# A gated conformer and state-space block on eight cores: G2 taken from the tables on GpSimd and ScalarE, the last output tile's end in smaller steps on two engines, z units between the output transposes

## The chip, the cores and the metric

The kernel runs on the 8 cores of one Trainium2 chip. Each core computes one batch row of the input (2048 tokens by 2048 channels) and needs nothing from another core. The metric is the time of one execution on the device, in microseconds (us), of the slowest core. Engines are named as the profile names them: PE (TensorE, matmuls and transposes), DVE (VectorE), ACT (ScalarE), POOL (GpSimd) and SP (SyncE, which here only issues transfers).

## The reference

One layer, cut to what matters (h is the input with 16 meta tokens ahead of it):

```python
xn = rmsnorm(h, norm_g)
v_c, g_c, z_c, u_s, z_s, gl_c, gl_s = split(xn @ w_in)
y_c = silu(layernorm(causal_conv(v_c * sigmoid(g_c), dw_w) + dw_b)) * silu(z_c)
lam_bar = exp(lam * step)                      # 64 groups, 64 complex states each
bu = einsum(b_bar, u_s)                        # b_bar from lam_bar, lam and b_mat
states = scan(lam_bar, bu)                     # s_t = lam_bar * s_(t-1) + bu_t
y_s = real(einsum(c_mat, states)) + d_skip * u_s
y_s = gelu(y_s);  y_s = y_s * sigmoid(y_s @ w_glu + b_glu) * silu(z_s)
merged = sigmoid(gl_c + b) * (y_c @ w_conv) + sigmoid(gl_s + b) * (y_s @ w_ssm)
out = rmsnorm(h + merged @ w_out, final_g)[16:]
```

## The kernel before

The matmul operands are bf16, the sums float32. A small recording layer (`Sched`) keeps for each engine a list of instructions in the order in which the Python code calls it, and works out the waits from the buffers that each one reads and writes. So an engine does its work strictly in the order of the code, and DMA queues (SP's and POOL's) do too. The stages follow one another on PE:

1. **Start** (0 to about 160 us). `consts()` builds small masks: POOL writes an iota row, DVE turns it into a mask. All these rows share one buffer (`SMPb`), so each POOL row waits until DVE has read the one before, and DVE waits for the next row. Then come the 17 input tiles (16 of x, and "m", the meta tokens): `norm(i)` squares and sums on ACT, takes a reciprocal on DVE (`rst`) and scales on DVE (`xs`); `trans(i)` transposes on PE into `xm`; `uproj(i, nb)` multiplies by one of the two halves of the weights `wu`. Tile i+3 of x goes into the same slot (`xt`, three of them) as tile i, so its load is issued when `norm(i)` has read that slot. The four loads of the first half of `wu` are issued by POOL at the start.
2. **State space** (about 160 to 500 us). 16 rounds q of four groups, with four steps st each. A step is `chain(g)` on DVE (`pq` = the matmul's result times the table `cs`, `zz`, the scan `ss`, `dd`), with PE working through `pump(1)` (half of a gate matmul unit, 8 matmuls of 512 columns, which need nothing of the scan), the next group's `vmm`, and preparations for the next round: `tab_a/b/c` (the table `cs`), `prep_wt`, `prep_wv`, `prep_g1`, `prep_g2`, `prep_m7`, `prep_t`, `ugt`. `ymm(q, par)` multiplies the scan's results with `TT`, `G1` and `G2`. G1 comes from two products of the tables `lw` and `bct` and their difference, three DVE instructions of 512 columns. G2 is G1 with its halves of 64 partitions exchanged and one sign turned: before, a matmul of G1 with the constant `PERM` into a PSUM bank, and a copy by ACT. The preparations and `ymm` share two PSUM banks in turn (`misc()`, banks 6 and 7): whoever takes a bank waits until the one before last has been read. `pump` halves that are left over at the end of the stage run there, so PE's work is the same whenever it is done.
3. **Gates, convolution, layer norm** (500 to 936 us), not touched.
4. **Output transposes and z units** (936 to about 1067 us). `yc_tr(b, h)` transposes the normalised convolution back (8 transposes of 128x128 into one of four PSUM banks), ACT applies silu with scale and bias into `YC[b]`. Before, the eight b's follow one another, with `fillg(1)` (one unit of the earlier z phase, while there are any) after each; then `zc_phase()` runs z units i = 8 to 15, four of 16 matmuls each (`z_unit`), which multiply into `YC[i - 8]`.
5. **Merge and output projection** (to the end). Output tile t is four `o_unit(t, n)` of 16 matmuls, DVE adds the input (`h`), ACT squares and sums, and the final norm scales and sends it. The last tile (`o_last`) does it in four pieces of 512 columns: four squares, a reduce, a square root, a reciprocal, four scalings on DVE, each followed by its transfer.

Since PE has the most to do, the code places the others' work around PE's order: a wait on PE is lost time, a wait elsewhere is lost only when PE comes to need what is late.

## Time and profile before

| what | us |
|---|---|
| three timed runs: median (lowest, highest) | 1682.09 (1681.53, 1707.98) |
| the profiled execution: its own time | 1683.64 |
| its span on the slowest core (core 2), first to last instruction | 1682.1 |
| spans of the eight cores | 1675.6 to 1682.1 |
| PE busy | 1625.8 (97%) |
| DVE, ACT, POOL busy | 729.9, 515.0, 62.6 |
| mean granted TensorE clock of core 2 | 0.993 |

All rows below are of core 2. The timeline gives instructions in order of time, neighbours of one kind merged, with the idle time before them and what ended it. Adding up busy time says little here, since PE is busy nearly throughout; one looks for the stretches in which it is not, and asks who ends each.

### The profile page before, as it was taken

To read this page: it belongs to the slowest core of one execution; us is meant where nothing else is said; L and a number is where in the kernel's file an instruction comes from. 1 tells how busy PE (TensorE), PEld (TensorE's weight loads), DVE (VectorE), ACT (ScalarE), POOL (GpSimd) and SP (SyncE) were. 2 spreads that over 40 slices of the span, in tenths; PEclk is the share of its full clock that TensorE was granted. 3 is DMA by queue.
4 is the path that set the end of the run, shared out by engine and by line. 5 is a ranking of instruction groups with operands and counts; after the bars stand their busy time and mean duration, and the time that the engine had idled before them with its cause. 6 is when DMAs were issued, how large, how long until landed. Compare 5 with 4: busy or idle time off the path is not lost.

```text
span 1682.1 us, 23373 instructions; the slowest of 8 cores (1675.6 to 1682.1 us)
## 1 busy us (share of the span) xinstructions
PE 1625.8 (97%) x9088; PEld 796.6 (47%) x9262; DVE 729.9 (43%) x1124; ACT 515.0 (31%) x751; POOL 62.6 (4%) x133
## 2 busy tenths in 40 slices
PE   5899999999999999999999999999999999999998
PEld 3444555555554444455554444444444444444443
DVE  4572788878840003565625211111112347543333
ACT  4663577777742110013322511111111000021111
POOL 1000000000000001000000000000000000000000
PEclk9999999999999999999999999999999999999999
DMA  9822132322349224982232203022221435454443
GB/s 220 235 67 50 30 85 57 74 66 57 76 87 177 50 39 55 113 116 37 51 70 38 51 13 63 0 38 38 39 38 38 150 118 193 164 164 150 150 154 122
DMA packets 33470, 148.61 MB, mean 88 GB/s; under 512 B 3969, under 2 KB 7169, under 8 KB 24193
## 3 DMA queue, kind: packets, MB, share of 16 engines
q0 software_dynamic: 13456, 58.20, 22.1%
q1 hardware_dynamic: 19906, 88.91, 15.4%
q8 instruction: 75, 1.23, 0.3%
q14 instruction: 33, 0.27, 0.1%
HBM read 178.03 MB, written 40.89 MB: 130 GB/s over the span
## 4 chain that ended last, share of the span: by engine, by line
PE 89%; ACT 4%; DVE 3%; issue 2%; DMA 1%; POOL 0%; DVEq 0%; ACTq 0%; POOLq 0%; SPq 0%
PE ps L257 87%; PE ps L276 2%; ACT cs L229 1%; DVE xs L245 1%; DMA xt<-x 1%; ACT xs L231 1%; ACT L229 1%; ACT yc L229 0%; DVE pt L235 0%; ACT wv L229 0%; ACT gst L229 0%; ACT tt L229 0%; PE ps L260 0%; DVE h L245 0%; DVE smp L235 0%
## 5 line engine op out<-in xcount | busy, mean ns | idle before, releaser
L257 PE MATMUL ps<-xm,wr 128*128 128x512 bf16 x1236 | 289.2, 379 | 3.7 <-ACT gst L229 1.6
L257 PE MATMUL ps<-wb,xm 128*128 128x512 bf16 x998 | 222.6, 381 | 1.8 <-issue 0.6
L257 PE MATMUL ps<-xm,zr 128*128 128x512 bf16 x1000 | 221.1, 379 | 1.3
L257 PE MATMUL ps<-wo,m 128*128 128x512 bf16 x1004 | 220.1, 379 | 1.1
L257 PEld LDWEIGHTS ps<-xm,wr 128*128 128x128 bf16 x1280 | 119.8, 98 | 129.5 <-issue 4.9
L257 PE MATMUL ps<-xm,gr 128*128 128x512 bf16 x752 | 168.7, 379 | 0.8
L257 PEld LDWEIGHTS ps<-wo,m 128*128 128x128 bf16 x1024 | 100.2, 98 | 120.8
L257 PEld LDWEIGHTS ps<-xm,zr 128*128 128x128 bf16 x1024 | 99.7, 98 | 118.2
L257 PEld LDWEIGHTS ps<-wb,xm 128*128 128x128 bf16 x1024 | 99.7, 98 | 118.3 <-issue 2.2
L231 ACT ACTIVATE jk<-h 128x2048 bf16<-128x2048 f32 (+1 forms) x19 | 31.2, 1641 | 324.8 <-DVE h L245 324.8
L257 PE MATMUL ps<-wu,xm 128*128 128x512 bf16 x496 | 117.9, 393 | 9.1 <-ACT wv L229 2.4
L245 DVE SCALAR_TENSOR_TENSOR ma<-tmp,ps 128x512 f32<-128x512 bf16 x48 | 33.0, 687 | 197.0 <-PE ps L257 197.0
L257 PEld LDWEIGHTS ps<-xm,gr 128*128 128x128 bf16 x768 | 75.1, 98 | 90.6
L229 ACT ACTIVATE tmp<-ps,bgh 128x512 bf16<-128x512 f32 x48 | 33.0, 687 | 212.3 <-PE ps L257 212.3
L229 ACT ACTIVATE tmp<-ps 128x512 bf16<-128x512 f32 x64 | 38.2, 597 | 173.0 <-PE ps L257 173.0
L245 DVE SCALAR_TENSOR_TENSOR h<-ps,x 128x512 f32<-128x512 f32 x64 | 43.7, 689 | 99.2 <-PE ps L257 83.3
L257 PEld LDWEIGHTS ps<-wu,xm 128*128 128x128 bf16 x512 | 50.6, 101 | 69.1 <-issue 17.2
L229 ACT ACTIVATE gst<-ps,bgh 128x512 bf16<-128x512 f32 x80 | 54.7, 683 | 81.8 <-PE ps L257 70.2
L257 PE MATMUL ps<-ys,mv 128*128 128x512 bf16 x314 | 68.9, 379 | 0.3
L257 PE MATMUL ps<-yc,mv 128*128 128x512 bf16 x313 | 68.9, 379 | 0.4
L235 DVE TENSOR_TENSOR yc<-yc,tmp 128x512 bf16<-128x512 bf16 x32 | 13.6, 425 | 107.5 <-ACT tmp L229 107.5
L245 DVE SCALAR_TENSOR_TENSOR vm<-vm,ps 16x128 bf16<-16x128 bf16 x8 | 2.3, 283 | 130.0 <-PE ps L260 129.4
(171 smaller groups left out, 1706.5 us busy)
## 6 DMA issues: line engine op xcount, KB each, us to landing
xt<-x SPq DMA_DIRECT2D x16, 1024.0 KB, 9.5
x<-x SPq DMA_DIRECT2D x16, 1024.0 KB, 6.9
out<-h SPq DMA_DIRECT2D x15, 1024.0 KB, 4.8
wr<-wm POOLq DMA_DIRECT2D x20, 512.0 KB, 6.9
gscr<-gst SPq DMA_DIRECT2D x20, 512.0 KB, 6.7
gr<-gscr SPq DMA_DIRECT2D x20, 512.0 KB, 3.6
wob<-wo POOLq DMA_DIRECT2D x8, 1024.0 KB, 23.3
zr<-wm POOLq DMA_DIRECT2D x16, 512.0 KB, 5.6
```

What stands on the lines that cost most here:

```text
L229: return S.op("act", lambda e: e.activation(out=out_, in_=in_, func=func, bias=bias, scale=scale), r, w, a)
L231: return S.op("act", lambda e: e.activation(out=out_, in_=in_, func=func, bias=bias, scale=scale, accum_out=accum), r, w, a)
L235: return S.op(eng, lambda e: e.tensor_tensor(out=out_, in0=in0, in1=in1, op=op), r, w, a)
L245: return S.op("dve", lambda e: e.scalar_tensor_tensor(out=out_, in0=in0, scalar=scalar, in1=in1, op0=op0, op1=op1), r, w, a)
L257: return S.op("pe", lambda e: e.matmul(out_, lhsT, rhs, start=start, stop=stop), r, w, signal=signal)
L276: return S.op("pe", lambda e: e.transpose(out_, in_, idn), r, w, signal=signal)
```

## The change

Four edits. (a) `PERM` and its matmul go. `prep_g2a(q)` computes G2's values from the tables on POOL: for each half of the groups two products and a sum, six instructions of 256 columns a round, float32; `prep_g2` becomes one ACT copy from `MP` with a sign per partition (`NSG`). `prep_g2a(q + 1)` stands behind `prep_g1(q + 1)` in step 2. (b) The iota rows of `consts()` get places of their own (`IOS`), and stand together on POOL. (c) `zc_phase` is cut up: z units 8 to 14 stand between the output transposes, one (four units of 16 matmuls) after each b from 1 on. (d) `o_last`: the last 512 columns are two matmul groups of 256, the gain is multiplied in before the sum is known, the sums of all but the last 256 columns are gathered while PE still works (`reduce`, `ts`), the last sum enters the square root with them as its bias, and the scaling is shared by ACT (pieces 0 and 1) and DVE (pieces 3 and 2).

```diff
-        PERM, PERMb = const("perm", [128, 128], BF16)
+        NSG, NSGb = const("nsg", [128, 1], F32)
...
+        IOS = T("ios", [128, 1024], F32, D0 + 94208)
+        ioff = [0]
+
+        def scratch(n):
+            o = ioff[0]
+            ioff[0] += n
+            assert ioff[0] <= 1024
+            return IOS.ap[:, o:o + n], IOS.buf(4 * o, 4 * o + 4 * n)
...
+            vb, vbb = scratch(16)
+            v16, v16b = scratch(16)
+            v8, v8b = scratch(8)
+            vp, vpb = scratch(1)
+            vs = [scratch(128) for _ in range(3)]
+            w2, w2b = scratch(16)
+            iota(vb, [[-1, 16]], -112, 1, vbb)
+            iota(v16.bitcast(I32), [[-1, 16]], 16, 1, v16b)
+            iota(v8.bitcast(I32), [[-1, 8]], 8, 1, v8b)
+            iota(vp, [[0, 1]], 0, 1, vpb)
+            for par in range(2):
+                iota(vs[par][0], [[1, 8], [0, 16]], 8 * par, 0, vs[par][1])
+            iota(vs[2][0], [[1, 16], [0, 8]], 0, 0, vs[2][1])
+            v32, v32b = scratch(1)
+            iota(v32.bitcast(I32), [[0, 1]], 0, 1, v32b)
+            ts(v32.bitcast(I32), v32.bitcast(I32), 31, None, ALU.bitwise_and, r=(v32b,), w=(v32b,))
+            cp("dve", PM32.ap, v32.bitcast(I32), r=(v32b,), w=(PM32b,))
...
-            v = io[:, 0:128]
-            iota(v, [[1, 128]], 0, -1, SMPb)
-            v2 = io[:, 128:256]
-            ts(v2, v, 64.0, None, ALU.is_equal, r=(SMPb,), w=(SMPb,))
-            stt(PERM.ap, v, -64.0, v2, ALU.is_equal, ALU.subtract, r=(SMPb,), w=(PERMb,))
-            iota(io[:, 0:16], [[-1, 16]], -112, 1, SMPb)
-            ts(MK7.ap, io[:, 0:16], 0.0, None, ALU.is_equal, r=(SMPb,), w=(MK7b,))
...
+            ts(MK7.ap, vb, 0.0, None, ALU.is_equal, r=(vbb,), w=(MK7b,))
+            ts(vp, vp, 64.0, None, ALU.is_lt, r=(vpb,), w=(vpb,))
+            for n, vi, vib, dst, db in ((16, v16, v16b, MK16, MK16b), (8, v8, v8b, MK8, MK8b)):
+                ts(vi.bitcast(I32), vi.bitcast(I32), n - 1, None, ALU.bitwise_and, r=(vib,), w=(vib,))
+                cp("dve", w2[:, 0:n], vi.bitcast(I32), r=(vib,), w=(w2b,))
+                ts(dst.ap, w2[:, 0:n], 0.0, None, ALU.is_equal, r=(w2b,), w=(db,))
+            ts(SGN.ap, vp, 2.0, -1.0, ALU.mult, ALU.add, r=(vpb,), w=(SGNb,))
+            ts(NSG.ap, SGN.ap, -1.0, None, ALU.mult, r=(SGNb,), w=(NSGb,))
...
             for par in range(2):
-                iota(v, [[1, 8], [0, 16]], 8 * par, 0, SMPb)
-                ts(SEL8.ap[:, par, :], v, PM32.ap, None, ALU.is_equal, r=(SMPb, PM32b), a=(SEL8b,))
-            iota(v, [[1, 16], [0, 8]], 0, 0, SMPb)
-            ts(SEL16.ap, v, PM32.ap, None, ALU.is_equal, r=(SMPb, PM32b), w=(SEL16b,))
+                ts(SEL8.ap[:, par, :], vs[par][0], PM32.ap, None, ALU.is_equal, r=(vs[par][1], PM32b), a=(SEL8b,))
+            ts(SEL16.ap, vs[2][0], PM32.ap, None, ALU.is_equal, r=(vs[2][1], PM32b), w=(SEL16b,))
...
+        MP = T("mp", [128, 4, 8, 16], F32, D0 + 65600)
+        MPb = [MP.buf(0, 1024), MP.buf(1024, 2048)]
+        MQ = [T("mq0", [128, 2, 8, 16], F32, D0 + 96800), T("mq1", [128, 2, 8, 16], F32, LWOFF + 8224)]
+        MQb = [t.buf() for t in MQ]
+
+        def prep_g2a(q):
+            for h in range(2):
+                g = slice(2 * h, 2 * h + 2)
+                tt(MP.ap[:, g], lwv(2, q)[:, g], bcv(3, q)[:, g], ALU.mult, r=(LWb, BCTb[q % 4]), w=(MPb[h],),
+                   eng="pool")
+                tt(MQ[h].ap, lwv(3, q)[:, g], bcv(2, q)[:, g], ALU.mult, r=(LWb, BCTb[q % 4]), w=(MQb[h],),
+                   eng="pool")
+                tt(MP.ap[:, g], MP.ap[:, g], MQ[h].ap, ALU.add, r=(MQb[h],), w=(MPb[h],), eng="pool")
+
         def prep_g2(q):
-            s = q % 2
-            bk = misc()
-            mm(ps[bk], PERM.ap, G1[s].ap.rearrange("p g t h -> p (g t h)"), True, True, r=(PERMb, G1b[s]),
-               w=(PB[bk],), signal=True)
-            act(G2[s].ap.rearrange("p g t h -> p (g t h)"), ps[bk], AF.Copy, r=(PB[bk],), w=(G2b[s],))
+            act(G2[q % 2].ap.rearrange("p g t h -> p (g t h)"), MP.ap.rearrange("p g t h -> p (g t h)"), AF.Copy,
+                scale=NSG.ap, r=tuple(MPb) + (NSGb,), w=(G2b[q % 2],))
...
@@ -916,6 +939,7 @@
                 if st == 2 and nx:
                     ugt(q + 1)
                     prep_g1(q + 1)
+                    prep_g2a(q + 1)
...
-        for b in range(8):
-            hs = [yc_tr(b, h) for h in range(2)]
-            for h, (pT, bk) in enumerate(hs):
-                act(YC.ap[:, b, h * 1024:(h + 1) * 1024], pT, AF.Silu, bias=PRM.ap[:, PR_LNB + b:PR_LNB + b + 1],
-                    scale=PRM.ap[:, PR_LNG + b:PR_LNG + b + 1], r=(PB[bk], PRMb),
-                    w=(YCB[b][2 * h], YCB[b][2 * h + 1]))
-            fillg(1)
-        for _ in gen:
-            pass
...
-        def zc_phase():
-            for i in range(8, 16):
-                for n in range(4):
-                    z_unit(i, n, YC, YCB)
...
+
+        def zc_m(i):
+            for n in range(4):
+                z_unit(i, n, YC, YCB)
...
+
+        for b in range(8):
+            hs = [yc_tr(b, h) for h in range(2)]
+            for h, (pT, bk) in enumerate(hs):
+                act(YC.ap[:, b, h * 1024:(h + 1) * 1024], pT, AF.Silu, bias=PRM.ap[:, PR_LNB + b:PR_LNB + b + 1],
+                    scale=PRM.ap[:, PR_LNG + b:PR_LNG + b + 1], r=(PB[bk], PRMb),
+                    w=(YCB[b][2 * h], YCB[b][2 * h + 1]))
+            fillg(1)
+            if b > 0:
+                zc_m(7 + b)
+        for _ in gen:
+            pass
+        zc_m(15)
...
-            for n in range(4):
+            S4 = [Buf() for _ in range(5)]
+            for n in range(3):
                 o_unit(t, n)
                 sl = slice(n * 512, (n + 1) * 512)
-                act(JK.ap[:, sl], h[:, sl], AF.Square, accum=q4[:, n:n + 1], r=(H5b[s][n],), a=(JKb, STF[t]))
-            S.op("dve", lambda e: e.tensor_reduce(out=q, in_=q4, axis=mybir.AxisListType.X, op=ALU.add),
-                 r=(STF[t],), w=(STF[t],))
-            act(q, q, AF.Sqrt, bias=NORM_EPS, scale=1.0 / D, r=(STF[t],), w=(STF[t],))
-            recip(rr, q, r=(STF[t],), w=(STF[t],))
-            for n in range(4):
+                act(JK.ap[:, sl], h[:, sl], AF.Square, accum=q4[:, n:n + 1], r=(H5b[s][n],), a=(JKb,), w=(S4[n],))
+                tt(h[:, sl], h[:, sl], FG.ap[:, sl], ALU.mult, r=(FGb,), w=(H5b[s][n],))
+            for i in range(2):
+                bk = nb8()
+                sl = slice(1536 + 256 * i, 1792 + 256 * i)
+                for k in range(16):
+                    l_, lb = mt(k, t)
+                    mm(ps[bk][:, 0:256], l_, WO[3].ap[:, k, 256 * i:256 * i + 256], k == 0, k == 15,
+                       r=(lb, WOb[3][k // 8]), w=(PB[bk],), signal=(k == 15))
+                stt(h[:, sl], ps[bk][:, 0:256], 0.5, X5[s].ap[:, sl], ALU.mult, ALU.add, r=(PB[bk], X5b[s]),
+                    w=(HL[i],))
+                act(JK.ap[:, sl], h[:, sl], AF.Square, accum=q4[:, 3 + i:4 + i], r=(HL[i],), a=(JKb,), w=(S4[3 + i],))
+                if i == 0:
+                    S.op("dve", lambda e: e.tensor_reduce(out=q, in_=q4[:, 0:4], axis=mybir.AxisListType.X,
+                                                          op=ALU.add), r=tuple(S4[0:4]), w=(STF[t],))
+                    ts(q, q, 1.0 / D, NORM_EPS, ALU.mult, ALU.add, r=(STF[t],), w=(STF[t],))
+            act(q4[:, 4:5], q4[:, 4:5], AF.Sqrt, bias=q, scale=1.0 / D, r=(STF[t],), w=(S4[4],))
+            recip(rr, q4[:, 4:5], r=(S4[4],), w=(STF[t],))
+            sl = slice(1536, 2048)
+            stt(h[:, sl], h[:, sl], rr, FG.ap[:, sl], ALU.mult, ALU.mult, r=(STF[t], FGb), w=tuple(HL))
+            for n in (0, 2, 1):
                 sl = slice(n * 512, (n + 1) * 512)
-                stt(h[:, sl], h[:, sl], rr, FG.ap[:, sl], ALU.mult, ALU.mult, r=(STF[t], FGb), w=(H5b[s][n],))
-                final.append(dma("sp", out_t[t][:, sl], h[:, sl], dsrc(), r=(H5b[s][n],)))
+                if n < 2:
+                    act(h[:, sl], h[:, sl], AF.Copy, scale=rr, r=(STF[t],), w=(H5b[s][n],))
+                else:
+                    ts(h[:, sl], h[:, sl], rr, None, ALU.mult, r=(STF[t],), w=(H5b[s][n],))
+            for n in (0, 3, 2, 1):
+                sl = slice(n * 512, (n + 1) * 512)
+                final.append(dma("sp", out_t[t][:, sl], h[:, sl], dsrc(), r=tuple(HL) if n == 3 else (H5b[s][n],)))
 
```

What moves, in three places. First POOL's list at the start, before: `smp` is the one shared scratch, `iot` and `jj` are tables, the last row loads the second half of `wu`.

```order
L473 IOTA iot_45 128x258
L473 IOTA jj_61 128x8 x2
L479 MEMSET hpi_65 128x1
L473 IOTA smp_85 128x128
L473 IOTA smp_85 128x16 x2
L473 IOTA smp_85 128x8
L473 IOTA smp_85 128x1 x2
L473 IOTA smp_85 128x128 x3
L279 DMA wu_34_76<-wu 128x2048 x4
```

And now, from the same place on:

```order
L366 IOTA ios_86 128x16 x2
L366 IOTA ios_86 128x8
L366 IOTA ios_86 128x1
L366 IOTA ios_86 128x128 x3
L366 IOTA ios_86 128x1
L366 IOTA iot_45 128x258
L366 IOTA jj_61 128x8 x2
L504 MEMSET hpi_65 128x1
```

The mask rows moved ahead of the tables, each has its own place, and the row for `PERM` is gone.

Second, PE in the state-space stage, from one `vmm` (`ug,wv`) to the next in steps 0 and 1 of a round, before (`wr` are gate matmuls, `wt` the transposes of `prep_wv`, `g,perm` the exchange, `cm,wt` the matmuls of `prep_m7`):

```order
L257 MATMUL ps<-ug_63_105,wv_68_110 128x258 x2
L257 MATMUL ps<-xm_67,wr_47_89 128x512 x8
L276 MATMUL ps<-idp_43,wt_72_114 128x128 x4
L257 MATMUL ps<-g_66_108,perm_44 128x512
L257 MATMUL ps<-xm_67,wr_47_89 128x512 x8
L257 MATMUL ps<-ug_63_105,wv_68_110 128x258 x2
L257 MATMUL ps<-cm_77_119,wt_72_114 128x16 x4
```

On POOL, which had only loads there, one round is now:

```order
L279 DMA wr_48_90<-wm 128x2048
L235 TENSOR_TENSOR mp_134<-lw_66,bct_84_126 128x256
L235 TENSOR_TENSOR mq_93_135<-lw_66,bct_84_126 128x256
L235 TENSOR_TENSOR mp_134<-mp_134,mq_93_135 128x256
L235 TENSOR_TENSOR mp_134<-lw_66,bct_84_126 128x256
L235 TENSOR_TENSOR mq_94_136<-lw_66,bct_84_126 128x256
L235 TENSOR_TENSOR mp_134<-mp_134,mq_94_136 128x256
```

On PE the row with `perm` left and nothing took its place; the bank that it used is free for `cm,wt`.

Third, PE at the output transposes (`co`), before (`zr` are z units):

```order
L276 MATMUL ps<-idp_43,co_148 128x128 x16
L257 MATMUL ps<-xm_67,zr_119_161 128x512 x16
L276 MATMUL ps<-idp_43,co_148 128x128 x16
L257 MATMUL ps<-xm_67,zr_119_161 128x512 x16
L276 MATMUL ps<-idp_43,co_148 128x128 x96
L257 MATMUL ps<-xm_67,zr_120_162 128x512 x64
```

And now:

```order
L276 MATMUL ps<-idp_43,co_152 128x128 x16
L257 MATMUL ps<-xm_67,zr_123_165 128x512 x16
L257 MATMUL ps<-xm_67,zr_124_166 128x512 x64
L276 MATMUL ps<-idp_43,co_152 128x128 x16
L257 MATMUL ps<-xm_67,zr_125_167 128x512 x64
L276 MATMUL ps<-idp_43,co_152 128x128 x16
```

The 96 transposes in a row became six times 16, with 64 matmuls behind each.

## Rows read from the trace of the kernel before

**Rows 1.** Timeline of PE, 936 to 985 us: start, duration, instruction, count [idle before].

```profile
945.29 1.95 PE L276 MATMUL ps<-idp,co 128*128 128x128 bf16 x32
947.79 0.61 PE L276 MATMUL ps<-idp,co 128*128 128x128 bf16 x8 [0.55 <-ACT yc L229]
...
956.12 29.09 PE L257 MATMUL ps<-xm,zr 128*128 128x512 bf16 x132
```

**Rows 2.** The chain that ended last, in order of time, about the first output transposes.

```profile
936.76 0.89 PE ps L276 x16
```

**Rows 3.** Timeline of ACT over the same transposes.

```profile
946.44 13.26 ACT L229 ACTIVATE yc<-ps,prm 128x1024 bf16<-128x1024 bf16 x12 [0.30 <-PE ps L276]
```

**Rows 4.** Timeline of PE, state space, one exchange and what follows it.

```profile
300.29 0.38 PE L257 MATMUL ps<-g,perm 128*128 128x512 bf16 x1
300.50 1.89 PE L257 MATMUL ps<-xm,wr 128*128 128x512 bf16 x8
```

**Rows 5.** Waits of PE, 185 to 480 us: total, times, longest.

```profile
PE ps L257 <- ACT wv L229: 2.5, 8, 0.4
```

**Rows 6.** Busy time in 200 to 460 us: PE, PEld, DVE, ACT, POOL; clock, DMA.

```profile
200.00:460.00 260.00, 255.06 (x1755) 139.37 (x1788) 212.72 (x374) 193.71 (x276) 7.95 (x15) 1.00 0.30 66
```

**Rows 7.** Waits of DVE in the same 260 us.

```profile
DVE pq L235 <- PE ps L257: 12.8, 14, 1.3
DVE cs L245 <- ACT cs L229: 8.4, 6, 1.4
DVE m L235 <- PE ps L257: 5.7, 7, 1.1
```

**Rows 8.** Groups of DVE instructions in the same 260 us: count | busy, mean ns.

```profile
L235 DVE TENSOR_TENSOR zz<-pq 128x258 f32<-128x258 f32 x53 | 22.7, 428 | 5.5
...
L251 DVE COPY ug<-ps 128x1024 bf16<-128x1024 bf16 x13 | 8.9, 683 | 0.0
```

**Rows 9.** Groups of POOL instructions that write whole rows, whole span.

```profile
L473 POOL IOTA iot<- 128x258 f32 x1 | 0.4, 403 | 0.0
...
L473 POOL IOTA jj<- 128x8 f32 x2 | 0.3, 156 | 0.1
```

**Rows 10.** The chain that ended last, the end of the kernel.

```profile
1668.37 6.00 PE ps L257 x27
...
1674.47 0.70 DVE h L245
...
1675.25 0.73 ACT jk L231 x2
...
1676.08 0.17 DVE ssq L1440
...
1676.33 0.21 ACT ssq L229
...
1676.91 0.75 DVE h L245
```

**Rows 11.** Transfers of the last tile: count, KB each, median us from issue to landing.

```profile
out<-h SPq DMA_DIRECT2D x4, 256.0 KB, 2.1
```

**Rows 12.** Waits of DVE, 11 to 19.2 us.

```profile
DVE sel L239 <- POOL smp L473: 1.6, 3, 0.5
DVE smp L239 <- POOL smp L473: 1.1, 3, 0.4
```

**Rows 13.** Timeline of DVE: the first scaling of an input tile.

```profile
19.09 2.35 DVE L245 SCALAR_TENSOR_TENSOR xs<-xt,rst,gf 128x2048 bf16<-128x2048 f32 x1
```

**Rows 14.** Timeline of PE, three waits of the start.

```profile
21.59 1.87 PE L276 MATMUL ps<-idp,xs 128*128 128x128 bf16 x16 [11.37 <-DVE rst L254]
...
31.49 1.02 PE L257 MATMUL ps<-wu,xm 128*128 128x512 bf16 x4 [1.75 <-DMA wu<-wu]
...
61.13 1.86 PE L276 MATMUL ps<-idp,xs 128*128 128x128 bf16 x16 [4.21 <-DVE xs L245]
```

**Rows 15.** Busy times, 39 to 42 us; last three: clock, DMA share, GB/s.

```profile
39.00:42.00 3.00, 3.00 (x22) 1.59 (x21) 2.21 (x2) 1.94 (x2) 0.53 (x1) 1.00 0.45 107
```

More of the change, by code:

```diff
@@ L878, in build @@
                     prep_g1(0)
+                    prep_g2a(0)
                     tab_c(0)
@@ L1305, in load_mw, with load_w4 @@
             return s
[L1307 to L1317 removed]
         w4 = []
[L1320 to L1321 removed]
+        def load_w4():
             j = len(w4)
             w4.append([load_gw(16 + j), load_gw(32 + j), load_mw(wcv_d[j]), load_mw(wss_d[j])])
+        def zc_m(i):
+            for n in range(4):
+                z_unit(i, n, YC, YCB)
+            if i < 10:
+                load_z(i + 4)
+            elif 12 <= i < 14:
+                load_z(i + 2)
+            if i >= 11 and len(w4) < 2:
+                load_w4()
+        for b in range(8):
[10 more added lines that the diff above has]
+        zc_m(15)
+        while len(w4) < 2:
+            load_w4()
         def pmm(w_, wb_, src, srcB, n, bk):
@@ L1417, in build @@
         STF = [Buf() for _ in range(16)]
+        HT = T("ht", [128, 512], F32, D0 + 73728 + 6144)
+        HL = [HT.buf(1024 * i, 1024 * i + 1024) for i in range(2)]
+        assert (NTILE - 1) % 3 == 0
         final = []
```

37 lines of the change are left out of this document (7 added, 30 removed).

## The prediction

> **What bounds the kernel now.** PE is busy for 97% of the span, so the first view to read is not the busy table but the list of what PE waits for, and then the timeline around each wait. The clock is near its full level throughout, so little is to be had there. Four places can be touched by this change. At the start PE waits 11.37 us for the first normalised tile, 1.75 us for weights and 4.21 us for a later tile [rows 14]. In the state-space stage it is busy for 255.1 of 260 us [rows 6], and about half of the rest is a wait for ACT's copy `wv` [rows 5]. At the output transposes it waits half a microsecond for each set of eight [rows 1]. At the end it has finished 7.7 us before the span does: its last matmul ends at 1668.37 + 6.00 = 1674.37, the span at 1682.1 [rows 10]. DVE, with 212.7 of the same 260 us [rows 6], is the engine that stands closest behind PE, and the reader should keep it in view: it is the one that GpSimd's new work may touch.
>
> **The sum is made against the profiled span of 1682.1 us.** The execution of that profile took 1683.64 us and the median of the runs is 1682.09, so I carry the differences over to the median unchanged.
>
> **Output transposes.** Before, the 12 sets of eight transposes for b = 2 to 7 run from 945.29 to 956.12, 10.83 us [rows 1]. They are held to ACT's pace: 12 silu evictions take 13.26 us, 1.1 us each [rows 3], and only four PSUM banks stand between the two engines. Where ACT is not behind, 16 transposes take 0.89 us [rows 2], so six pairs take 5.35 us, and about 0.15 us of the old stretch is the pipeline's tail that a z unit covers. With four z units of 16 matmuls after every pair (132 matmuls seen in 29.09 us [rows 1], so 14 us for 64) ACT has 14 us for two silu evictions and four products, and none of it reaches PE. Gain: 10.83 - 0.15 - 5.35 = **5.3 us**. The cover is the z units themselves; without it the old pace would be back. The units' weights are no new wait, since the tiles for i = 8 to 11 are in their slots before, and the later ones are issued in the same order on POOL's queue, now before two copies of weights to DRAM that the earlier z phase leaves there; nothing on that queue is wanted within 14 us. Bounds: 4.5 (a silu late once or twice) to 5.5.
>
> **G2, the part on PE.** Sixteen matmuls of 512 columns go. One lasts 0.38 us, but the next row starts 0.21 us after it [rows 4], so the gain is 16 x 0.21 = 3.4 us. With them goes a turn of the two shared PSUM banks: before, `prep_m7` took the bank that `wv` had been written to one place earlier, and PE waited for ACT to read it; now another preparation's bank, read long ago, comes up. That is the 2.5 us of [rows 5]. Together **-5.9 us**, if nothing else in the stage becomes late. The ACT copy stays, of the same size; it now waits for POOL, and behind it on ACT stand the tanh that free PE's gate banks, so it costs something only if POOL is later than the round that it has.
>
> **G2, the part on POOL.** Six two-input float32 instructions of 256 columns a round. No row shows one. POOL writing alone costs 0.156 us for 8 columns and 0.403 for 258 [rows 9], so 0.15 us fixed and 1 ns a column. Two inputs and an output cost at least one such pass, p = 0.40 us each, and at most three passes one after another, 0.15 + 3 x 0.25 = 0.90. DVE's row of that width, 0.428 [rows 8], lies near the lower end. Six are 2.4 to 5.4 us in a round of 20 us, and the result is wanted a round later, so POOL itself is never late; its gate loads, which stand behind the six in its queue, are wanted two units later. What counts is whether POOL's reading holds up DVE. A round leaves DVE 26.9 / 13 = 2.1 us in which it waits for others [rows 7]; PE's shorter round takes 0.35 of that, so 1.7 us can be lost without cost. Lower bound: nothing is shared, C = -5.9. Upper bound: each of the six holds DVE for its whole length, except where DVE reads PSUM (`ug`, 0.68 [rows 8], and a `pq`, taken alike with the short ones beside them: 1.5 us in all). DVE then loses 6p - 1.5: 0.9 us at p = 0.40, 1.7 at 0.53, 3.9 at 0.90. At up to 0.53 the round still goes by PE. At 0.90, 15 rounds lose 15 x (3.9 - 1.7) = 33 us, less some 3 us that the queue between PE and DVE gives once: C = +24. I take p near 0.55 (one read after the other costs little more than the row of DVE's), with small local stalls where `ymm` follows the last `dd` closely: **C = -5.9 + 0.9 = -5.0 us**.
>
> The Trainium skill, SBUF — State Buffer, "Who interferes with whom", speaks against this edit: a DVE instruction with two SBUF inputs and a GpSimd one that reads SBUF exclude each other, the second blocked until the first ends. No row of before shows the two side by side. Its page GPSIMD Engine Reference, 3.1, gives 4497 ns for a two-input instruction of 2048 columns, so some 0.7 us for 256 as an estimate; by both rules the whole sum would be near 1681.
>
> **Constants at the start.** DVE's waits for POOL in `consts()` go, 2.7 us in six waits [rows 12]; two DVE instructions for `PERM` go, one of a single column comes, and independent rows can now follow without a hand-over, together an estimated 0.8 us. The first `xs`, at 19.09 [rows 13], starts about 3.5 us earlier, and so do its transposes, which ended PE's wait of 11.37 us. But the next thing that PE needs is the last quarter of the weights, which landed at 31.49 [rows 14]; these share the transfer engines with x. PE gains nothing before that point. What can last is that the loads of later tiles are issued earlier: in 39 to 42 us the transfer engines were only 45% busy [rows 15], 1.65 us lost, and the wait of 4.21 us at 61.13 is for a tile that such a load feeds. Lower bound of the gain: -1 us (x tiles delay the weights by that); upper 3.5. I take **1.5 us**.
>
> **The end.** Before, from PE's end to the first scaling: 1674.37 to 1676.91, 2.54 us, then 0.75 us until the first piece can go [rows 10]. Now the last add is half as wide (0.70 becomes about 0.43, as `zz` with 258 columns [rows 8]), the last square too (0.73 becomes about 0.55), and the reduce with its hand-over (0.25) stands under the matmuls. That is 0.27 + 0.18 + 0.25 = 0.7 us. The 32 half-width matmuls cost what 16 full ones did. The four pieces, 1 MB, then leave in a row, as before; the last landed 2.1 us after its issue [rows 11], and sharing the scaling between two engines brings it to its queue no later than the transfers want it. I add 0.1 for the first piece: **-0.8 us**; bounds 0.4 and 1.2 (if the transfers are less than full).
>
> **Sum.** -5.3 - 5.0 - 1.5 - 0.8 = -12.6, so 1682.1 - 12.6 = **1669.5 us**.
>
> **Rivals.**
> *DVE becomes the bound of the state-space stage* (the slower side). Place: steps 2 and 3 of each round, behind ACT's copy of G2, where POOL starts its six. For it: DVE has 2.1 us to spare of 20, and most of its rows (`zz`, `ss`, `dd`, `mt`) read two SBUF tensors. Against it: 15 of the 20 us round are free of POOL work. The other edits give 7.6 us, so the kernel is slower than before once C is over +7.6: 15 x (6p - 1.5 - 1.7) - 3 - 5.9 = 7.6 gives p = 0.72. At p = 0.8 C is +15, the time 1690.
> *Held up, but little* (p = 0.6 to 0.72): by the same formula C between -3 and +7.6, the time 1671.5 to 1682.
> *Nothing shared, and the start passes through whole*: -5.5 - 5.9 - 3.5 - 1.2 = -16.1, the time 1666.
> *The start gives nothing*, as the weights' landing and not DVE sets PE's pace: 1671; its 0.2 lie inside my forecast's chance and range.
>
> **How the numbers follow.** My forecast, POOL's work absorbed, with the start between nothing and 2.5 us: 0.52, own range 1667 to 1673. All gains whole: 0.13, about 1666. Held up a little: 0.22, 1671.5 to 1682. DVE the bound: 0.13, over 1682, of which a third is above 1690. The range that leaves two in ten out goes from 1665 to 1683: it drops most of the case in which DVE is the bound, and the lower edge of the case with all gains whole. A change of this kernel that a measurement can tell from none at this work's bound is 2%, 34 us: no case reaches it downwards, and upwards only p over about 1.0 with every instruction blocked: faster 0.01, same 0.97, slower 0.02.
>
> **What would show it.** The transposes' waits for `yc` gone from PE, sixteen transposes in 0.9 us each time: right. PE's waits for `wv` gone from the state-space stage and its round near 19.6 us: right; new PE waits for DVE there (`dd`, `pq`, `ug`), a `zz` longer than 0.43 us, or a round over 20 us: the rival on DVE. POOL's row for the six instructions gives p at once. First `xs` near 15.5 us, and the wait at 61 us shorter by 1 to 2 us. PE's end to the span's end 6.9 us instead of 7.7. Wrong would be above all p over 0.6 together with blocked DVE rows.

## The result, and the profile of the changed kernel

| | before | changed |
|---|---|---|
| time, median | 1682.09 us | 1669.69 us |
| profiled execution: time, span of its slowest core | 1683.64, 1682.1 | 1669.39, 1667.8 |

The ratio of the times is 0.9926, with a 95% interval of 0.9897 to 0.9954: 12.4 us less. The medians are of all runs; of the fast ones alone, as the ratio is, they are 1681.81 and 1669.39. The predicted 1669.5 us is met, but not by the terms that it was summed from. To see that, every core's span is cut at places of PE's order that both kernels have. The table gives means over the eight cores of one profiled execution.

| stretch | predicted | before | changed | difference |
|---|---|---|---|---|
| span's start to the first matmul on `g,dd` | -1.5 | 193.2 | 194.0 | +0.8 |
| first to last matmul on `g,dd` (state space) | -5.0 | 302.6 | 296.0 | -6.6 |
| to the first output transpose | 0 | 437.2 | 436.8 | -0.4 |
| to the first matmul on `xm,gr` (transposes, z units) | -5.3 | 129.8 | 124.6 | -5.2 |
| to the start of PE's last matmul | 0 | 607.6 | 607.7 | +0.1 |
| to the span's end | -0.8 | 8.2 | 7.6 | -0.6 |

The third stretch lasts either 435.7 or 437.4 us on a core, in both kernels, so its 0.4 us is no effect of the change. Apart from it and the first, the cores agree within 0.5 us in every stretch; the first differs by up to 6 us between cores of one execution. Its differences are therefore read below from means over several kernels.

**Output transposes.** Timeline of PE in the changed kernel (start, duration, instruction, count):

```profile
928.04 1.06 PE L276 MATMUL ps<-idp,co 128*128 128x128 bf16 x16
928.93 3.62 PE L257 MATMUL ps<-xm,zr 128*128 128x512 bf16 x16
932.39 1.06 PE L276 MATMUL ps<-idp,co 128*128 128x128 bf16 x16
```

The next row starts 0.89 us after sixteen transposes, as in [rows 2]. The half-microsecond waits for `yc` of [rows 1] are gone.

**State space.** PE's waits in 185 to 480 us; busy times of 200 to 460; two waits of DVE, groups of DVE and groups of POOL in the same 260 us (count | busy, mean ns):

```profile
PE ps L257 <- ACT gst L229: 1.9, 7, 0.5
```

```profile
200.00:460.00 260.00, 256.65 (x1784) 141.35 (x1816) 233.81 (x384) 198.24 (x279) 79.51 (x99) 1.00 0.29 67
```

```profile
DVE cs L245 <- ACT cs L229: 4.4, 4, 1.1
...
DVE m L235 <- PE ps L276: 0.5, 3, 0.2
```

```profile
L815 DVE TENSOR_TENSOR_SCAN ss<-r,zz 128x258 f32<-128x258 f32 x54 | 41.6, 771 | 5.6
...
L235 DVE TENSOR_TENSOR zz<-pq 128x258 f32<-128x258 f32 x54 | 24.9, 460 | 5.6
...
L235 DVE TENSOR_TENSOR dm<-mk,prm 128x64 f32<-128x64 f32 x14 | 8.5, 606 | 0.0
```

```profile
L235 POOL TENSOR_TENSOR mp<-mp,mq 128x256 f32<-128x256 f32 x28 | 25.1, 898 | 4.0
...
L235 POOL TENSOR_TENSOR mp<-lw,bct 128x256 f32<-128x256 f32 x28 | 23.9, 852 | 97.3 <-ACT g L229 97.2
```

PE's wait for `wv` [rows 5] is gone. DVE is busy for 234 us instead of 213 [rows 6] and waits 0.5 us for PE instead of 18.5 [rows 7]; `zz` takes 460 ns instead of 428 [rows 8]. Yet PE waits for DVE nowhere.

**The start.** Timeline of DVE (the first scaling) and of PE, then busy times with clock and DMA share in the last three columns:

```profile
14.35 2.35 DVE L245 SCALAR_TENSOR_TENSOR xs<-xt,rst,gf 128x2048 bf16<-128x2048 f32 x1
```

```profile
16.85 1.86 PE L276 MATMUL ps<-idp,xs 128*128 128x128 bf16 x16 [6.72 <-DVE rst L254]
...
26.89 0.58 PE L257 MATMUL ps<-wu,xm 128*128 128x512 bf16 x1 [3.02 <-DMA wu<-wu]
...
32.73 1.86 PE L257 MATMUL ps<-wu,xm 128*128 128x512 bf16 x4 [3.98 <-DMA wu<-wu]
34.39 1.91 PE L276 MATMUL ps<-idp,xs 128*128 128x128 bf16 x16
36.10 3.86 PE L257 MATMUL ps<-wu,xm 128*128 128x512 bf16 x16
```

```profile
15.00:18.00 3.00, 1.15 (x12) 1.18 (x13) 2.90 (x3) 1.08 (x3) 0.00 (x0) 1.00 1.01 255
...
30.00:33.00 3.00, 0.27 (x1) 0.14 (x2) 0.17 (x1) 2.21 (x3) 0.56 (x1) 0.50 1.00 321
33.00:36.00 3.00, 3.00 (x20) 2.05 (x19) 2.79 (x2) 0.60 (x1) 0.00 (x0) 0.50 1.04 306
...
39.00:42.00 3.00, 2.95 (x27) 1.82 (x27) 1.92 (x2) 2.16 (x6) 0.53 (x1) 1.00 0.48 78
```

The first `xs` is 4.7 us earlier than in [rows 13]. What follows is not: the wait has moved from before the first transposes [rows 14] to the last quarter of the weights, which comes at 32.73 instead of 31.49. The four matmuls on it take 1.86 us instead of 1.02, at a granted clock of 0.50. And the hole in the transfers between 39 and 42 us [rows 15] is still there.

**The end.** Timeline of the changed kernel:

```profile
1658.79 1.80 PE L257 MATMUL ps<-wo,m 128*128 128x256 bf16 x15
...
1661.43 0.42 ACT L231 ACTIVATE jk<-h 128x256 bf16<-128x256 f32 x1 [0.99 <-DVE h L245]
...
1662.03 0.29 ACT L229 ACTIVATE sq<-sq,ssq 128x1 f32<-128x1 f32 x1
1662.43 0.16 DVE L254 RECIPROCAL rst<-sq 128x1 f32<-128x1 f32 x1 [1.09 <-ACT sq L229]
...
1663.48 1.79 SPq L279 DMA_DIRECT2D out<-h  x4
```

PE's end, 1660.59, to the span's end is 7.2 us against 7.7 [rows 10].

### The profile page after: what moved, and what is told of

It is laid out like the page before. It is cut to its first block, busy times and chain, and to the rows that moved or that the text cites. A ratio compares the mean times of both kernels' runs of the same rounds, so it can differ in the third digit from the quotient of the medians.

```text
span 1667.8 us, 23497 instructions; the slowest of 8 cores (1665.5 to 1667.8 us)
## 1 busy us (share of the span) xinstructions
PE 1619.2 (97%) x9089; PEld 797.3 (48%) x9262; DVE 746.7 (45%) x1126; ACT 520.0 (31%) x755; POOL 143.3 (9%) x228
## 4 chain that ended last, share of the span: by engine, by line
PE 90%; ACT 3%; DMA 2%; DVE 2%; issue 2%; POOL 0%; ACTq 0%; DVEq 0%; SPq 0%; POOLq 0%
PE ps L257 87%; PE ps L276 2%; DMA wu<-wu 2%; DVE xs L245 1%; ACT cs L229 1%; DMA xt<-x 1%; ACT L229 1%; DVE pt L235 0%; ACT xs L231 0%; ACT gst L229 0%; ACT tt L229 0%; PE ps L260 0%; ACT jk L231 0%; DVE h L245 0%; DVE smp L235 0%
## 5 line engine op out<-in xcount | busy, mean ns | idle before, releaser
L257 PE MATMUL ps<-wo,m 128*128 128x512 bf16 (+1 forms) x1019 | 219.9, 376 | 1.1
L231 ACT ACTIVATE jk<-h 128x2048 bf16<-128x2048 f32 (+2 forms) x20 | 31.4, 1569 | 324.3 <-DVE h L245 324.3
L245 DVE SCALAR_TENSOR_TENSOR h<-ps,x 128x512 f32<-128x512 f32 (+1 forms) x65 | 43.8, 681 | 93.5 <-PE ps L257 76.0
```

Source lines behind the costliest of these rows:

```text
L231: return S.op("act", lambda e: e.activation(out=out_, in_=in_, func=func, bias=bias, scale=scale, accum_out=accum), r, w, a)
L245: return S.op("dve", lambda e: e.scalar_tensor_tensor(out=out_, in0=in0, scalar=scalar, in1=in1, op0=op0, op1=op1), r, w, a)
L257: return S.op("pe", lambda e: e.matmul(out_, lhsT, rhs, start=start, stop=stop), r, w, signal=signal)
```

## Experiments

### Each of the four edits alone

start_only, the new constants alone (PERM stays, with scratch of its own):

```diff
-        io = SMP.ap.rearrange("p a b -> p (a b)")[:, 0:256]
+        IOS = T("ios", [128, 1024], F32, D0 + 94208)   # scratch(n): a slice of its own for each iota
```

> Only the new constants' scratch is put into the kernel before (each iota has its own slice; PERM and the G2 matmul stay). Stage named: from the span's start to the first matmul on `g,dd`, mean of the eight cores, 193.2 us before. Theory T (the start is bound by its transfers: x tile 3 goes out earlier and takes its share from the first weights, so A0 waits for `wu` instead): 193 to 195 in this stage, the whole within 1.5 us of the time before, either sign. Theory P (the prediction's own step: three fewer waits ahead of GpSimd's first descriptors shorten the start): 191.7, the whole 1.5 us shorter.

g2_only, `prep_g2a` and the new `prep_g2` alone:

```diff
-            mm(ps[bk], PERM.ap, G1[s].ap.rearrange("p g t h -> p (g t h)"), True, True, r=(PERMb, G1b[s]),
+                    prep_g2a(q + 1)
```

> Only G2 is changed in the kernel before: six GpSimd operations and one ScalarE copy a round in place of the matmul on PERM; the constants stay as before, with NSG added and PERM taken out. Stage named: first to last matmul on `g,dd`, mean of the eight cores, 302.6 us before. Theory O (the terms are only mis-sized: 16 matmuls and 2.5 us of waiting for ScalarE go, and the sharing of SBUF takes no time from TensorE since VectorE keeps some spare time): 295.7 to 296.5 there, the whole 6 to 7 us shorter. Theory P (as predicted, 5.0 in all): 297.6. A third, that part of the 6.6 us comes out of the earlier start of the stage in the changed kernel: 298 or more, with the rest seen in start_only.

z_only, the z units between the transposes alone:

```diff
             fillg(1)
+            if b > 0:
+                zc_m(7 + b)
```

> Only the z units are put between the output transposes of the kernel before. Stage named: from the first output transpose to the first matmul on `xm,gr`, mean of the eight cores, 129.8 us before. By the prediction's step 5.3 us shorter, so 124.5, and nothing given back later: the whole 5.0 to 5.5 us shorter. A rival, that part of it is given back in the gate stage because ScalarE is behind with the z units: the stage after is longer by more than 0.5 us.

tail_only, the new `o_last` alone:

```diff
+            for i in range(2):
+                sl = slice(1536 + 256 * i, 1792 + 256 * i)
```

> Only the last output tile's end is as in the changed kernel. Stage named: from TensorE's end to the span's end, mean of the eight cores, 8.2 us before. By the trace of the changed kernel 7.6, so 0.6 us; by the prediction's sum 7.4. The whole 0.4 to 1.0 us shorter, which the interval alone may not tell from nothing.

| kernel | time, us | ratio to before (95%) | its own stretch, us |
|---|---|---|---|
| start_only | 1683.74 | 0.9997 to 1.0041 | start 194.9 |
| g2_only | 1673.17 | 0.9931 to 0.9965 | state space 295.7 |
| z_only | 1676.54 | 0.9956 to 0.9982 | transposes 124.6 |
| tail_only | 1681.39 | 0.9956 to 1.0037 | end 7.6 |

(The kernel before took 1682.22 beside them.) The stretches are those of the changed kernel, and of the others, the two with a spread of their own aside, none moves by more than 0.3 us: next to nothing is given back later. G2 is worth 6.9 us alone, the transposes 5.3, the end 0.6. The new constants shorten nothing; the start is 194.9 where the four kernels with the old constants (before, g2_only, z_only, tail_only) have 191.9 to 193.2. They also cost 0.3 us in the state-space stage, on every core: 302.9 in start_only against 302.6 before. PE's waits there for ACT's `gst` are 1.9 us in start_only, as in the changed kernel, where the kernel before has

```profile
PE ps L257 <- ACT gst L229: 1.6, 7, 0.3
```

That is the difference between G2's 6.9 us alone and the 6.6 of the changed kernel. Why ACT comes later there is not shown.

### Where G2's gain comes from

bank_turn puts back the turn of the shared banks, but not the matmul:

```diff
         def prep_g2(q):
+            misc()
```

> The changed kernel with one bank of the shared PSUM turn skipped where the matmul for G2 stood, so that the next transposes find the bank that they found before. Stage named: first to last matmul on `g,dd`, 296.0 us in the changed kernel, 302.6 before. Theory B (2.5 of the 6.6 us came from the turn of the banks, the rest from the 16 matmuls themselves): TensorE's waits for ScalarE `wv` between 185 and 480 us are back at about 2.5 us, and the stage is 298.0 to 298.7. Theory Q (the matmul's own queueing was the whole of it, the turn plays no part): no such wait, 296.0.

The state-space stage takes 301.1 us. On one core: waits of PE in that stage, and timelines of PE and of ACT around one of them.

```profile
PE ps L257 <- ACT wv L229: 4.1, 7, 0.6
```

```profile
298.64 0.39 PE L276 MATMUL ps<-idp,wt 128*128 128x128 bf16 x4
...
301.59 0.25 PE L257 MATMUL ps<-cm,wt 128*128 128x16 bf16 x4 [0.62 <-ACT wv L229]
```

```profile
299.55 1.14 ACT L229 ACTIVATE cs<-cs,magic 128x1032 f32<-128x1032 f32 x1
300.59 0.86 ACT L229 ACTIVATE wv<-ps 128x512 bf16<-128x512 bf16 x2
```

The transposes of `wt` are written from 298.64 on, ACT reads them only behind its step on `cs`, and `cm,wt`, which has the same bank again, waits for that. So theory B holds in kind, and its size was off: the bank turn is worth 5.1 us (301.1 to 296.0) and the matmuls only 1.7 (from 302.9 in start_only, which has the same constants, to 301.1). Where they stood, PE had to wait for `wv` anyway: without them that wait grows from 2.1 us in the stage to 4.1, which takes back 2.0 of their 3.4. Of the turn's 5.1 us the waits for `wv` show 4.1; the rest is in no wait row (PE's busy time is 1.1 us longer in bank_turn, 295.2 against 294.1).

### What GpSimd's work costs VectorE

pool_twice does the six operations twice; pool_writes replaces them by six memsets that read nothing, so it leaves out G2's values.

```diff
-            for h in range(2):
+            for h in (0, 1, 0, 1):                                                  # pool_twice
...
+            for _ in range(6):                                                      # pool_writes
+                S.op("pool", lambda e: e.memset(mp, 0.5), r=(LWb, BCTb[q % 4]), w=tuple(MPb))
```

> The changed kernel with the six GpSimd operations done twice, so twelve a round. In the changed kernel VectorE is busy 234 us between 200 and 460, against 212 before, so six operations cost it 1.4 us a round, and its waits are down to 6.8 us there (0.5 a round); the stage's length from first to last matmul on `g,dd` is 296.0. Theory A (the two engines hold each other up in turn, some 0.23 us for each GpSimd operation): VectorE loses 1.4 us more and has 0.5 to give, so the stage is longer by 0.5 to 1.2 us a round, 8 to 18 in all, and TensorE waits for VectorE `pq`, `m` or `dd` again. Theory F (VectorE stands still for a GpSimd operation's whole length, 0.64 to 0.73 us unhindered): six more cost 4 us a round, 50 to 60 in all. Theory N (nothing is shared): 296.

> The changed kernel with the six GpSimd operations replaced by six memsets of `mp`, 128x512 f32 each, which read nothing from SBUF; G2 is left wrong. In the changed kernel `ss`, `dd`, `mt` and `zz` of VectorE take 771, 748, 741 and 460 ns as means between 200 and 460 us, against 695, 693, 684 and 428 before, and `dm` 606 against 217. Theory R (it is GpSimd's reading of SBUF that holds VectorE up): with the memsets they are back at the times of before, within 5 ns for the first four, and VectorE's busy time near 212. Theory W (any GpSimd work on SBUF does it, writing too): they stay up in proportion to GpSimd's busy time.

The stage takes 317.7 us in pool_twice and 295.9 in pool_writes. Busy times from the first to the last matmul on `g,dd` on the same core (PE, PEld, DVE, ACT, POOL): before, changed, pool_twice with a wait of its PE, pool_writes with a group of its DVE (200 to 460 us) and of its POOL.

```profile
193.50:496.10 302.60, 296.72 (x2030) 161.85 (x2069) 235.19 (x411) 215.01 (x304) 8.48 (x16) 1.00 0.32 71
```

```profile
194.00:490.00 296.00, 294.06 (x2054) 160.65 (x2053) 253.10 (x414) 216.99 (x304) 80.68 (x100) 1.00 0.33 72
```

```profile
196.20:514.00 317.80, 299.70 (x2053) 159.69 (x2054) 279.32 (x415) 217.74 (x305) 160.72 (x186) 0.99 0.31 67
```

```profile
PE ps L257 <- DVE dd L235: 15.1, 12, 2.1
```

```profile
194.00:489.90 295.90, 293.97 (x2054) 160.63 (x2053) 235.43 (x413) 216.60 (x304) 52.59 (x100) 1.00 0.33 72
```

```profile
L235 DVE TENSOR_TENSOR zz<-pq 128x258 f32<-128x258 f32 x53 | 22.7, 429 | 5.5
```

```profile
L754 POOL MEMSET mp<- 128x512 f32 x84 | 44.2, 526 | 107.2 <-ACT g L229 98.9
```

Six operations cost DVE 17.9 / 16 = 1.1 us a round, the next six 26.2 / 16 = 1.6; with memsets it is back at 235 us and `zz` at 429 ns. So it is GpSimd's reading that holds DVE up (theory R), as a mean by 0.2 to 0.3 us for each operation and not by its whole length (F: stage 346 to 356). Theory A is right in kind, and its 18 us are 3.7 short. Since the memsets leave the stage at 295.9, the 1.1 us a round cost PE nothing.

### What the start hangs on

In the names below T3 stands for the transposes of tile 3, A0 for the sixteen matmuls of tile 0 with the first half of the weights `wu`, a B unit for the same with the second half.

w_first holds x tile 3 back to the last quarter of the first weights, gate_mid to the second. late_b is no_start (below) with the second weights and the B units later; early_late, with the new constants, puts weights and A0 ahead of x tiles 1 and 2 as well.

```diff
-        ev_x[3] = load_x(3)
+        ev_x[3] = load_x(3, (ev_w[3],))          # w_first; gate_mid: ev_w[1]
...
-        b_after = {8: 1, 9: 1, 10: 2, 11: 2, 12: 2, 13: 2, 14: 1, 15: 2}
+        b_after = {11: 2, 12: 2, 13: 2, 14: 2, 15: 2}                            # late_b, early_late
...
-        order = ["T0", "N2", "T1", "N3"]
+        order = ["T0", "N1", "A0", "T1", "N2", "A1", "T2", "N3", "T3", "N4"]     # early_late
```

> The changed kernel with one wait more: the load of x tile 3 waits for the last quarter of the first weights `wu`. In the changed kernel that load goes out ahead of them, TensorE waits 7.0 us for `wu` on the slowest core, and the granted clock is 0.50 between 30 and 36 us; from the span's start to the first matmul on `g,dd` it takes 194.0 us as the mean of the cores (192.5 with the old constants, over 32 cores of four kernels; 194.9 in the kernel before with the new constants alone). Theory O (order: the earlier x loads cost because they take their share from the weights that A0 waits for): the wait for `wu` falls under 3 us, the half clock goes, and the stage takes 190.5 to 192.5, the whole 1.5 to 3.5 us shorter than the changed kernel. Theory L (the transfers take as long in any order, and what A0 gains T3 loses): 193.5 to 194.5.

> The changed kernel with the load of x tile 3 waiting for the second of the four quarters of the first weights (in w_first it waited for the last; there the weights came in time, but the transfer engines stood at a busy share of 0.26 to 0.43 between 27 and 33 us, and the start took 197.4). Theory O (the earlier load costs by the share it takes from the weights; held back without a gap it costs nothing): the share of the transfers stays at 0.9 or more between 15 and 36 us, and the first matmul on `g,dd` comes at 191.5 to 193 as the mean of the cores. Theory C (the cost comes from something else in the new constants): 194 to 195 with no gap in the transfers. A gap in the transfers again: above 195, and by as much as the gap is long.

> no_start with the second weights `wu[1]` asked for later (quarters behind x tiles 7, 9, 11 and 13 in place of 3, 5, 7 and 9) and the B units from A11 on (ten of them between the A units, in place of thirteen from A8 on). If the transfers bound the start up to 66 us, 2 MB less in front of the x tiles take away TensorE's waits for `xs` between 58 and 70 us (0 to 5.6 by core): 189.5 to 191.5 to the first matmul on `g,dd`. If TensorE is the bound from 33 us on, or ScalarE falls behind in the row of A units without B units: 192.5 or more.

> The changed kernel with the first weights in front of x tiles 1 and 2 (their loads wait for the first and the third quarter of `wu`), A0 ahead of T1, and the second weights and B units as in late_b. If the order of the transfers is what the start hangs on, A0 ends near 22 us in place of 34, the tiles after it are paced by their x loads (about 5 us each at 210 GB/s, the rate between 6 and 24 us), so that TensorE is one tile or about 4 us ahead at 40 us: 187 to 190 to the first matmul on `g,dd`. If the same number of bytes is waited for in any order, or the loads behind a wait open gaps in the transfers as in w_first: 192.5 or more.

None of the four shortens the start. It takes 197.4 us (w_first, beyond both its theories), 194.6 (gate_mid, where theory C put it: no hole, and the cost elsewhere), 200.7 (late_b) and 210.3 (early_late), the last two on the side of their 192.5 or more, and far beyond it. Rows of w_first (busy times), gate_mid (the same), late_b (waits of PE, 8 to 200 us) and early_late (busy times):

```profile
27.00:30.00 3.00, 1.56 (x8) 0.53 (x7) 0.98 (x2) 0.00 (x0) 0.00 (x0) 1.00 0.26 52
30.00:33.00 3.00, 3.00 (x27) 1.85 (x26) 0.00 (x0) 0.00 (x0) 0.00 (x0) 1.00 0.43 156
```

```profile
27.00:30.00 3.00, 0.72 (x2) 0.00 (x0) 0.00 (x0) 0.00 (x0) 0.00 (x0) 0.50 1.01 288
30.00:33.00 3.00, 1.47 (x4) 0.59 (x5) 0.00 (x0) 0.79 (x1) 0.34 (x1) 0.50 1.01 341
```

```profile
PE ps L257 <- ACT xm L250: 5.5, 1, 5.5
PE ps L257 <- DVE rst L254: 3.3, 1, 3.3
```

```profile
36.00:39.00 3.00, 2.77 (x25) 1.56 (x23) 2.14 (x2) 0.73 (x2) 0.00 (x0) 1.00 0.01 3
```

In w_first the weights come in time (the wait for them ends at 29.1 us as a mean), but on the core shown the transfers stand for 0.74 x 3 + 0.57 x 3 = 3.9 us, and the start is 3.4 us longer than in the changed kernel's profile. In gate_mid there is no hole, the weights are waited for until 31.6, and PE's clock on the core shown is at 0.50 all the same. In late_b the row of A units without B units shows waits for ACT and DVE that the B units had covered. early_late opens holes again (a share of 0.01).

The remaining question was the clock. warm_after, warm_old (on no_start) and warm_gate (on gate_mid) leave every transfer where it is and give PE extra matmuls during the wait, into a bank that nothing reads:

```diff
+                    for _ in range({8: 6, 12: 18}.get(k, 0)):                               # A0 only
+                        mm(ps[7], xmt(t, 0), WU[0].ap[:, 0, :], True, True, r=(XMB[t], WUB[0][0]), w=(PB[7],))
```

> The changed kernel with 6 and 18 extra matmuls (128x512, into a PSUM bank that nothing reads) ahead of A0's third and last quarter, where TensorE otherwise stands and waits for `wu`. In the five runs with the new constants and nothing held back, T3 starts at 39.8 to 40.9 as the mean of the cores and the first matmul on `g,dd` at 194.0 to 196.2; in the five with the old ones at 37.0 to 39.6 and 191.9 to 193.2. Theory H (most of the loss is the half clock after the wait: the last four matmuls of A0 take 1.86 us in place of 1.02, T2 1.91 in place of 1.06): the granted clock stays at 0.9 or more between 30 and 36, T3 starts at 37.7 to 38.5, and the stage takes 192 to 193. Theory W (the loss is the later weights alone): T3 stays above 39.3, the stage at 194.

> no_start (the old constants, the other three edits) with 14 such matmuls ahead of A0's last quarter. There four of eight cores had full clock lost in 30 to 36 us, T3 at 39.6 and the stage at 193.1 as means. Theory H: no half clock, T3 at 37.3 to 38.2, the stage 191.3 to 192.5, the whole up to 1.5 us under no_start's 1668.35. Theory W: 193 and 1668.

> gate_mid (x tile 3 behind the second quarter of the weights) with 6 and 16 such matmuls. There the last weights were waited for until 31.6, an hour-glass of the changed kernel's 32.5, with the clock at half in 27 to 36 all the same, T3 at 39.0 and the stage at 194.6. Theory H: T3 at 36.8 to 37.8, the stage 191 to 192.5, the whole 1665 to 1668. Theory W: T3 39, the stage 194 to 195.

warm_after, timeline of PE and busy times on the core shown for the changed kernel:

```profile
32.81 1.02 PE L257 MATMUL ps<-wu,xm 128*128 128x512 bf16 x4 [0.99 <-DMA wu<-wu]
33.67 1.06 PE L276 MATMUL ps<-idp,xs 128*128 128x128 bf16 x16
```

```profile
33.00:36.00 3.00, 2.95 (x26) 1.87 (x26) 1.55 (x2) 2.82 (x6) 0.00 (x0) 1.00 1.01 344
```

| means over the eight cores, us | first transposes | A0's last quarter | T3 | waits for `xs` after 36 us | first `g,dd` |
|---|---|---|---|---|---|
| old constants, five kernels | 20.6 to 21.6 | 30.8 to 32.7 | 37.0 to 39.6 | 2.2 to 4.1 | 191.9 to 193.2 |
| new constants, five kernels | 16.9 to 17.4 | 32.5 to 33.4 | 39.8 to 40.9 | 2.6 to 3.5 | 194.0 to 196.2 |
| warm_after | 16.9 | 33.3 | 38.5 | 3.6 | 193.2 |
| warm_old | 20.6 | 32.8 | 38.1 | 3.5 | 193.4 |
| warm_gate | 17.0 | 30.6 to 31.9 (six cores) | 37.4 | 3.7 | 193.1 |

(Five kernels each: before, g2_only, z_only, tail_only, no_start; and start_only, the changed kernel, bank_turn, pool_twice, pool_writes.) With the new constants x goes out earlier and the last quarter of the weights comes later; T3 is 2.5 us later (40.4 against 37.9, means of the five), the first `g,dd` 2.4 us (195.1 against 192.6). With PE kept busy the clock stays at 1.00 although the weights are as late as ever, and T3 returns by 1.9 us. So most of what T3 loses is the half clock (theory H). For the length of the stage that is not shown. Against the kernels that they are built from, the three with extra matmuls have T3 earlier by 1.2 us (warm_after), 1.5 (warm_old) and 1.6 (warm_gate), but the stage goes from 194.0 to 193.2, from 193.1 to 193.4 and from 194.6 to 193.1; no_start has a lowered clock on seven of its eight cores in 30 to 36 us, T3 at 39.6, and still 193.1. T3 at 37.4 brings the stage no earlier than T3 at 38.5, with waits for `xs` alike (3.7 and 3.6). warm_old and warm_gate miss their stages, and what takes up the gain on T3 stays open.

### The changed kernel without the new constants

> The changed kernel without the new scratch of the constants (G2, the transposes and the last tile as in the changed kernel, the constants in the old order with NSG added). If the three gains add up and the start's edit costs what start_only showed: 192.5 us to the first matmul on `g,dd` as the mean of the cores (mean of 32 cores of the four kernels with the old constants), 295.6 for the state-space stage, 124.6 for the transposes, 7.6 for the end; the mean span 1663.5 against 1666.7 in the changed kernel, the time 1666 to 1668, so 1.5 to 3.5 us under it. If the start's edit is worth nothing either way: 1669 to 1670.

no_start took 1668.35 us, ratio 0.9901 to 0.9928; its start is 193.1, its mean span 1665.0 against 1666.7. The three gains add up, and by the medians the constants' edit costs 1.3 us of them, though the intervals overlap. warm_after took 1668.82 (0.9903 to 0.9934), warm_old 1668.41 (0.9887 to 0.9929), warm_gate 1669.54 (0.9906 to 0.9937): none can be told from the changed kernel.

## Why the prediction was right, and where it was not

**Output transposes: right.** 5.3 us forecast, 5.2 measured, by the mechanism given.

**G2: the mechanism was right, three sizes were off.** The waits for `wv` went with the bank turn, as the step said. (1) The two pieces of the 5.9 were counted as independent. The runs give 1.7 for the matmuls and 5.1 for the turn: a matmul that stands in front of a wait is partly hidden by that wait, and taking it away uncovers it. Their sum came out 1.0 us too small in g2_only, 0.7 in the changed kernel, where the new constants take back 0.3. (2) p was taken as 0.55 us; unhindered the operations take 0.63 to 0.73. POOL in the changed kernel, with DVE's rows beside it:

```profile
299.54 0.63 POOL L235 TENSOR_TENSOR mp<-lw,bct 128x256 f32<-128x256 f32 x1 [7.29 <-ACT g L229]
...
300.92 0.73 POOL L235 TENSOR_TENSOR mp<-mp,mq 128x256 f32<-128x256 f32 x1
301.61 1.03 POOL L235 TENSOR_TENSOR mp<-lw,bct 128x256 f32<-128x256 f32 x1
302.60 1.09 POOL L235 TENSOR_TENSOR mq<-lw,bct 128x256 f32<-128x256 f32 x1
```

```profile
301.17 1.03 DVE L815 TENSOR_TENSOR_SCAN ss<-r,zz 128x258 f32<-128x258 f32 x1
302.31 0.89 DVE L235 TENSOR_TENSOR dd<-ss,cs 128x512 bf16<-128x512 f32 x1
303.12 0.68 DVE L251 COPY ug<-ps 128x1024 bf16<-128x1024 bf16 x1
```

(3) The formula 6p - 1.5 gives 2.5 us a round at p = 0.67, and the rival *held up, but little* a time of 1678 there; DVE lost 1.1. The rows show why: the two engines take turns, and whichever comes second waits until the first has ended. `ss`, 0.70 us unhindered, is issued at 301.17 beside an operation of POOL that ends at 301.65, and ends 0.55 us behind that; POOL's next, 0.63 unhindered, ends 0.44 behind `ss`; `dd`, 0.69 unhindered, ends 0.56 behind that one. This holds throughout the changed kernel's stage: in 196 to 485 us each core has 55 rows of VectorE with two SBUF inputs that start while an operation of POOL runs, and every one ends 0.11 to 0.15 us less than its own unhindered length after that operation's end. So VectorE loses only what is left of the operation in front of it, less those 0.11 to 0.15 us, and nothing where it reads PSUM (`ug` 0.68 us beside POOL's work, as without), and GpSimd waits for VectorE as well. The formula let only VectorE wait, and each time for a whole operation. The spare time was judged about right: 1.7 us a round forecast; in pool_twice DVE loses 44.1 / 16 = 2.8 and the stage 1.4, so 1.4 were free. The rival on DVE thus has the right mechanism, and its point lies between six and twelve operations.

What the Trainium skill, SBUF — State Buffer, "Who interferes with whom", says of the two engines agrees with the traces: a VectorE instruction with two SBUF inputs contends with a GpSimd instruction that reads SBUF, not with one that only writes (memsets, `zz` 429 ns). That the second is blocked until the first ends, as the prediction read it, is what the rows above show. The 0.7 us that the prediction estimated from the Trainium skill, GPSIMD Engine Reference, 3.1, agrees with 0.63 to 0.73. The time near 1681 that it drew from both does not follow, since it charged VectorE with a whole operation each time.

**The start: wrong, and it hid the gain on G2.** The term of 1.5 us failed, and in it the step "what can last is that the loads of later tiles are issued earlier". It noted that x and the weights share the transfer engines, and kept 1.5 us of gain nevertheless. Between 15 and 36 us these engines have a share near 1.0, so an earlier x load is a later weight: the weights' last quarter came 1.2 us later on the cores shown (1.6 as means over the eight), and the half clock behind that wait came on top for T3. The hole at 39 to 42 us was not filled; the loads that feed it wait for slots of `xt`. In the two profiled executions the start is 0.8 us longer, by the means of five kernels 2.4, which is beyond the lower bound of -1. The rival *the start gives nothing* was nearer and still too kind.

**The end: right in kind**, 0.6 for 0.8. The square root with a bias from memory takes 0.29 us where it took 0.21 [rows 10], and hand-overs stay: from the square root's start to the reciprocal's 0.40.

**The sum, and the chances.** -1.5 - 5.0 = -6.5 was forecast for start and G2, +0.8 - 6.6 = -5.8 came. Two errors of opposite sign made the total look better founded than it was: that it came within 0.2 us is luck. The step from the time to the chances failed too. It took 2%, 34 us, as the least that can be told from no change, and so gave "same" 0.97 to its own 12.6 us. The interval of the ratio, 0.9897 to 0.9954, is 0.6% wide and lies wholly below 1, so 12.4 us can be told from none, and that bound was far too coarse for this kernel.

## What to carry to other kernels

A wait hides the work in front of it: before adding "instruction removed" and "wait removed" on one engine, ask how long the wait is without the instruction. Where the transfer engines are full, an earlier load is paid for by the load that it overtakes, so look for what the engine needs last, not first. Holding loads back behind a wait is no way out either: in w_first a hole of 3.9 us in the transfers cost 3.4. Where two engines exclude each other, charge each instruction with what is left of the one in front of it, and let both wait; the spare time of the one that is needed decides, and here 1.1 of 1.4 us were used up before anything showed.
